# Experts 14 and 15 summed on TensorE, and the gathered rows of token tiles 2 and 3 added on GpSimd

### What is the reference?

```python
def reference(x, ...):
    for i in range(DEPTH):                      # DEPTH = 2
        h = _rms_norm(x, mix_norm_g[i])
        x = x + (neighborhood_attention if i % 2 == 0 else differential_attention)(h, ...)
        h = _rms_norm(x, ffn_norm_g[i])
        x = x + hierarchical_moe(h, ...)

def hierarchical_moe(h, wr_g, br_g, wr_e, br_e, w_gate, w_up, w_down):
    g_p, g_idx = lax.top_k(softmax(xt @ wr_g + br_g), 1)
    e_l, e_idx = lax.top_k(e_in, TOP_K_INNER)   # two experts of the chosen group
    gate = softmax(e_l) * g_p
    ...
        hid = silu(xb @ w_gate[e]) * (xb @ w_up[e])
        return hid @ w_down[e]
    ...
    y = zeros.at[slot_tok].add(ys * slot_w[:, None])
```

### What does the change do?

Experts 0 to 13 go by `y_rows` as before, but ScalarE multiplies their rows by the gate of each slot while it copies them out of PSUM. The slots' gates come from eight small matmuls in bank 7. A slot of expert 14 or 15 is pointed at one row of zeros. The eight gathers start once the rows of expert 13 are written and the gate projection of expert 15 is done; VectorE adds those of token tiles 0 and 1 to `x`, GpSimd those of tiles 2 and 3. The results of experts 14 and 15 stay in SBUF, split in a high and a low part, and TensorE adds them up per token tile with two selection matrices (`picks`); VectorE adds that sum from PSUM to `x`. The loads of two of the three first weight chunks of layer 1 are issued later, since they share the ring with the gathered rows.

```diff
@@ gpsimd
+                pool.wait_ge(slots_ready, layer + 1)
+                pool.wait_ge(unit_used, nth(GATE, NE - 1) + (UNITS * layer + 2))
+                pool.wait_ge(y_written, 16 * GATHERED * (layer + 1) + 16)
+                for t in range(TT):
+                    for a in range(2):
+                        pool.indirect_dma_start(y_got(layer, t, a), None, y_rows,
...
+                for t in range(2, TT):
+                    pool.wait_ge(y_loaded[t], 32 * (layer + 1))
+                    link(pool.tensor_tensor(x[:, t, :], x[:, t, :], y_got(layer, t, 0), ALU.add))
+                    pool.tensor_tensor(x[:, t, :], x[:, t, :], y_got(layer, t, 1), ALU.add).then_inc(early_added_pool, 1)
...
-                pool.wait_ge(slots_ready, layer + 1)
-                pool.wait_ge(y_written, 16 * NE * (layer + 1) + 16)
-                for t in range(TT):
-                    for a in range(2):
-                        pool.indirect_dma_start(y_got_of[layer][:, t, a, :], None, y_rows,
...
                 if layer == 0:
                     norm(2)
@@ scalar
+                def y_high(i, at):
+                    e = GATHERED + i
+                    act.wait_ge(unit_used, nth(DOWN, e) + (done + 2))
+                    for n in range(2):
+                        act.activation(rounded(y_part(i, 0)[:, n * CH:(n + 1) * CH]), bank(at + n), ACT.Copy,
+                                       scale=slot_gate[:, e:e + 1]).then_inc(y_copied, 1)
...
-                results(NE - 2)
-                act.wait_ge(unit_used, done + UNITS)
...
+                y_high(0, 2)
+                if layer == 0:
+                    w_high(1, 0, 0)
+                    w_high(1, 0, 1)
+                y_high(1, 6)
@@ vector, ahead of expert 0 (the gates were computed after the slots before)
+                for a in range(2):
+                    dve.tensor_tensor(gate_hot[a], e_hot[a], bc(gate[:, a], NE), ALU.mult).then_inc(hits_ready, 1)
                 unit_low(UP, 0, 0, 0)
+                xT_lower(0)
                 unit_low(UP, 0, 0, 1)
-                xT_lower(0)
+                full(7)
+                dve.tensor_copy(slot_gate, bank(7, NE)).then_inc(slot_gate_ready, 1)
...
                 expert(0, 0, first=True)
+                for i in range(2):
+                    dve.tensor_tensor(picks[i], iota.unsqueeze(1).to_broadcast([P, TT, P]), bc(tok_from[:, i], P),
+                                      ALU.is_equal).then_inc(hits_ready, 1)
@@ vector, at the end of a layer
+                early_add(0)
+                early_add(1)
+                y_low(0, 2)
+                y_low(1, 6)
...
+                last_add(0)
+                last_add(1)
+                if layer == 0:
                     w_low(1, 0, 0)
+                    norm(2, 0)
+                last_add(2)
+                if layer == 0:
+                    hT_low(1, 0)
+                    norm(2, 1)
+                last_add(3)
...
@@ sync
                 if layer == 0:
-                    for s in range(3):
-                        load(1, s, qkv_use(1, s, 0), cols(qkv_w[1], s), KD)
+                    load(1, 0, qkv_use(1, 0, 0), cols(qkv_w[1], 0), KD)
...
+                if layer == 0:
+                    sp.wait_ge(early_added, 2)
+                    sp.wait_ge(early_added_pool, 2)
+                    load(1, 1, qkv_use(1, 1, 0), cols(qkv_w[1], 1), KD)
+                    sp.wait_ge(chunk_done[0], qkv_use(1, 0, 0))
+                    load(1, 2, qkv_use(1, 2, 0), cols(qkv_w[1], 2), KD)
@@ tensor
-                down(NE - 1, 1, first=True, to=4)
+                down(NE - 1, 1, first=True, to=6)
...
+                def add_up(i, t):
+                    pe.wait_ge(y_split, 4 * layer + 2 * i + 2)
+                    for part in range(2):
+                        for n in range(2):
+                            ins = pe.matmul(bank(SUM_BANK[t] + n), picks[i][:, t, :], rounded(y_part(i, part)[:, n * CH:(n + 1) * CH]),
+                                            start=i == 0 and part == 0, stop=i == 1 and part == 1)
...
+                for t in range(3):
+                    add_up(0, t)
+                for t in range(3):
+                    add_up(1, t)
+                add_up(0, 3)
+                add_up(1, 3)
```

More of the change, by code:

```diff
@@ L36 @@
 EPS = 1e-6
-N_PARAM = 16
+N_PARAM = 17
 HIGHEST = 3e38
@@ L43 @@
 FAR_ROW = 1 << 20
+GATHERED = NE - 2
+ZERO_ROW = GATHERED * P
 TILE_COLS = P // ROWS
@@ L153, in further_dve @@
     return 2 * q + (ROWS_LISTED + 1 + ("xT", "hid").index(step))
+OVER_ADDED = ROWS_LISTED + 2 * NE * MORE
 def further_pe(q, step):
@@ L283, in build @@
         beyond = cut(2, TT)
+        slot_gate = cut(NE)
+        tok_last, tok_from = cut(2), cut(2, TT)
+        gate_hot = [e_logit, chosen]
         def view(name):
@@ L315, in build @@
         hits = [hits_all[:, a] for a in range(2)]
-        y_last = xg
+        hits_over = [rounded(first_hi[:, 1024 + 512 * a:1536 + 512 * a]).rearrange("p (t n) -> p t n", t=TT) for a in range(2)]
+        picks = [rounded(first_hi[:, 512 * i:512 * i + 512]).rearrange("p (t n) -> p t n", t=TT) for i in range(2)]
+        SUM_BANK = (0, 4, 2, 6)
         rsum_rows = first_hi[:, 0:SEQ]
@@ L335, in spent_ring @@
             return ring[:, a:a + 6, :].rearrange("p a n -> p (a n)")
-        y_got_of = [spent_ring(layer)[:, 0:8 * D].rearrange("p (t a n) -> p t a n", t=TT, a=2) for layer in range(2)]
+        over_got_of = [spent_ring(layer)[:, 0:8 * D].rearrange("p (t a n) -> p t a n", t=TT, a=2) for layer in range(2)]
         w_over_of = [spent_ring(layer).rearrange("p (s n) -> p s n", s=3) for layer in range(2)]
@@ L347, in raw_unit, with y_got, y_part @@
             return ring[:, at + b, :]
+        def y_got(layer, t, a):
+            at = chunk_base(layer) + ODD_PLACE[GATE] if a else 6 - chunk_base(layer) + 2 * UP
+            return ring[:, at:at + 2, :].rearrange("p a (t n) -> p (a t) n", n=D)[:, t, :]
+        def y_part(i, part):
+            return down_hi[:, i, part * D:(part + 1) * D]
         def hi_unit(kind, b, e):
@@ L470, in w_hi_of @@
         def w_hi_of(layer, c, b):
+            if layer == 1 and c == 0:
+                return ring[:, 10 + b, :]
             return early_w(layer) if c == 6 and b == 0 else w_hi[:, b]
@@ L497, in load @@
                 for b in halves:
-                    if layer and use == per_layer[s] + 1:
-                        sp.wait_ge(unit_used, nth(s, NE - 2) + b + 1)
+                    if layer and s == 0 and use == per_layer[s] + 1:
+                        sp.wait_ge(unit_used, nth(GATE, NE - 2) + b + 1)
                     sp.dma_start(half_chunk(layer, s, b).rearrange("p (k n) -> p k n", k=k // 2),
@@ L612, in _ @@
                 if layer == 0:
-                    for s in range(3):
-                        load(1, s, qkv_use(1, s, 0), cols(qkv_w[1], s), KD)
+                    load(1, 0, qkv_use(1, 0, 0), cols(qkv_w[1], 0), KD)
                 with sp.If(fullest(sp, layer) > P):
                     sp.wait_ge(unit_used, UNITS * (layer + 1))
+                    sp.wait_ge(early_added, 2 * (layer + 1))
+                    sp.wait_ge(early_added_pool, 2 * (layer + 1))
                     with sp.Fori(0, NE) as e:
@@ L733, in _ @@
                 link(pool.memset(xg, 0.0))
+                if layer == 0:
+                    pool.dma_start(y_rows[ZERO_ROW:ZERO_ROW + 1], xg[0:1, :]).then_inc(table_written, 16)
+                    pool.wait_ge(table_written, 64)
                 pool.wait_ge(h_written, 16 * TT * (layer + 1))
@@ L765, in _ @@
                     pool.wait_ge(mo[layer].y_written, 16 * NE * MORE + 16)
+                    pool.memset(over_got_of[layer], 0.0).then_inc(mo[layer].one, 1)
+                    pool.wait_ge(mo[layer].one, NE * MORE + 1)
                     for t in range(TT):
                         for a in range(2):
-                            pool.indirect_dma_start(y_got_of[layer][:, t, a, :], None, y_over, bass.IndirectOffsetOnAxis(
+                            pool.indirect_dma_start(over_got_of[layer][:, t, a, :], None, y_over, bass.IndirectOffsetOnAxis(
                                 ap=slot_over[:, a * TT + t:a * TT + t + 1], axis=0),
@@ L895, in _ @@
                 else:
[L896 to L901, removed]
+                    for t in range(TT):
+                        act.wait_ge(x_done, t + 1)
+                        square(t)
+                        if t:
+                            turned(t - 1)
+                    turned(TT - 1)
                 act.wait_ge(h_ready, TT * (2 * layer + 1))
@@ L1113, in expert @@
                     hidT_high(e)
+                    if first:
+                        act.wait_ge(slot_gate_ready, layer + 1)
                     unit_high(DOWN, e, odd, free=None if first else True)
@@ L1126, in _ @@
                 hidT_high(NE - 1)
-                results(NE - 2)
-                act.wait_ge(unit_used, done + UNITS)
[L1129 to L1132, removed]
```

(103 more changed lines are left out.)

39 lines of the change are left out of this document (20 added, 19 removed).

### What did one profiled run look like?

The page is one execution under the profiler, slowest core; times in us unless marked ns, Lnnn a source line. Parts: engine busy times, 40 slices in busy tenths (PEclk is TensorE's granted clock), DMA queues, the critical chain, the costliest instruction groups (busy, mean ns, idle before and its releaser), DMA issues.

```text
span 1288.9 us, 16854 instructions
## 1 busy us (share of the span) xinstructions
PE 1153.5 (89%) x5788; PEld 928.6 (72%) x5788; DVE 852.5 (66%) x1021; ACT 735.9 (57%) x937; POOL 239.7 (19%) x227
## 2 busy tenths in 40 slices
PE   5999999895999999999299997888967999999991
PEld 4878766584778888888288885556866788888881
DVE  4333266535698998886633317988446998888983
ACT  4433366525487788785334325666253878787760
POOL 3503564001111110010500161222011111001102
PEclk9999999896899999999599998999968999999996
DMA  9532232174799999999421320000836999999956
GB/s 307 162 132 94 92 104 72 67 264 153 251 353 397 391 394 387 390 387 332 164 82 66 131 94 28 31 29 3 323 132 215 347 395 391 392 386 382 388 199 229
DMA packets 131571, 294.32 MB, mean 228 GB/s; under 512 B 14408, under 2 KB 20696, under 8 KB 131520
## 3 DMA queue, kind: packets, MB, share of 16 engines
q1 hardware_dynamic: 113552, 253.57, 54.7%
q10 hardware_dynamic: 10928, 22.73, 4.6%
q0 software_dynamic: 7040, 17.34, 4.1%
HBM read 278.37 MB, written 23.62 MB: 234 GB/s over the span
## 4 chain that ended last, share of the span: by engine, by line
PE 82%; DVE 7%; issue 4%; ACT 3%; DMA 3%; POOL 1%; SPq 0%; DVEq 0%; POOLq 0%; ACTq 0%
PE psum L1666 27%; PE psum L1984 27%; PE psum L2009 13%; PE psum L1969 2%; PE psum L1787 2%; PE psum L1686 1%; DVE h L1355 1%; PE psum L1759 1%; PE psum L1771 1%; PE psum L1992 1%; PE psum L1867 1%; PE psum L1640 1%; POOL ring L779 1%; PE psum L1693 1%; PE psum L1851 1%
## 5 line engine op out<-in xcount | busy, mean ns | idle before, releaser
L1984 PE MATMUL psum<-ring_rounded,work_rounded 128*128 128x512 f32 x512 | 201.3, 393 | 0.0
L1666 PE MATMUL psum<-work_rounded,hT_rounded 128*128 128x512 f32 x480 | 189.9, 396 | 1.8 <-DVE ring_rounded L1181 1.8
L1666 PE MATMUL psum<-work_rounded,h_rounded 128*128 128x512 f32 x448 | 176.3, 393 | 0.0
L1666 PE MATMUL psum<-ring_rounded,hT_rounded 128*128 128x512 f32 x416 | 163.7, 394 | 0.0
L2009 PE MATMUL psum<-down_hi_rounded,work_rounded 128*128 128x512 f32 x480 | 156.1, 396 | 0.0
L1429 DVE TENSOR_TENSOR ring_rounded<-ring,down_hi_rounded 128x2048 fp32r<-128x2048 f32 x60 | 134.8, 2289 | 31.1 <-ACT down_hi_rounded L1059 31.1
L1181 DVE TENSOR_TENSOR ring_rounded<-ring,work_rounded 128x2048 fp32r<-128x2048 f32 x30 | 68.9, 2299 | 123.4 <-ACT work_rounded L821 123.4
L1429 DVE TENSOR_TENSOR ring_rounded<-ring,h_rounded 128x2048 fp32r<-128x2048 f32 x64 | 143.8, 2289 | 0.7 <-ACT h_rounded L1059 0.7
L1429 DVE TENSOR_TENSOR ring_rounded<-ring,hT_rounded 128x2048 fp32r<-128x2048 f32 x64 | 143.8, 2286 | 0.0
L1059 ACT ACTIVATE h_rounded<-ring 128x2048 fp32r<-128x2048 f32 x64 | 119.1, 1917 | 3.6 <-DMA h_rows<-h 3.6
L821 ACT ACTIVATE work_rounded<-ring 128x2048 fp32r<-128x2048 f32 x30 | 57.3, 1915 | 107.6 <-PE psum L1666 103.5
(11 more groups left out here) (195 smaller groups left out, 2063.0 us busy)
## 6 DMA issues: line engine op xcount, KB each, us to landing
ring<-in_moe_w_gate SPq DMA_DIRECT2D x64, 1024.0 KB, 10.6
ring<-in_moe_w_up SPq DMA_DIRECT2D x64, 1024.0 KB, 12.8
ring<-in_moe_w_down SPq DMA_DIRECT2D x64, 1024.0 KB, 12.7
y_rows<-work ACTq DMA_DIRECT2D x32, 512.0 KB, 6.9
ring<-in_na_w_qkv SPq DMA_DIRECT2D x12, 1024.0 KB, 9.8
ring<-in_diff_w_qkv SPq DMA_DIRECT2D x12, 1024.0 KB, 7.9
ring<-in_na_w_o SPq DMA_DIRECT2D x4, 1024.0 KB, 6.3
h_rows<-h ACTq DMA_DIRECT2D x8, 512.0 KB, 4.9
```

Source lines behind the costliest of these rows:

```text
L1666: ins = pe.matmul(bank(b0 + t), rounded(l), rounded(r[:, k, :]), start=b == 0 and k == 0 and n == 0, stop=b == 1 and k == 3 and n == 2)
L1984: ins = pe.matmul(bank(to), rounded(l[:, k, :]), rounded(r), start=k == 0 and n == 0, stop=k == KD - 1 and n == 2)
```

### What were the times without the change?

| | |
|---|---|
| median of three runs | 1292.49 us (1290.2 to 1293.25) |
| the profiled execution's own time | 1290.71 us |
| its span | 1288.9 us |
| busy share PE, DVE, ACT, POOL | 89%, 66%, 57%, 19% |
| chain that ended last: PE, DVE, issue, DMA | 82%, 7%, 4%, 3% |
| granted TensorE clock, mean | 0.95 of full speed |
| 620 to 635 us: PE busy, DMA share | 0.57 us of 15, 0.60 to 0.89 |
| 1265 to 1288.9 us: PE busy | 0 us |

### What was expected?

TensorE was taken to bound the kernel through the experts but stand still at each layer's end; 15 us (layer 1) plus 11 (layer 0) minus 4 (VectorE) gave 22 us less, 1270.5 us, 8 times in 10 between 1262 and 1281.

### Did it help?

The edit saved 0.92% of the run time.

The changed kernel took 1280.20 us in the median of four runs (1280.0 to 1280.92), the kernel before 1292.56 us in four (1290.2 to 1293.25): the ratio is 0.9908 with a 95% interval of 0.9893 to 0.9923, so 12.4 us less. The profiled execution took 1280.23 us, its span is 1278.4 us, 10.5 us less than the span before.

What follows compares the result with a forecast made beforehand.

Steps and rivals of the forecast that it cites:

- 15 us less at the end of layer 1: End of layer 1: with gathers started earlier, the end falls near 1274 us instead of 1288.9, 15 us earlier.
- 11 less at the end of layer 0: End of layer 0: layer 1's transposes begin near 627 us instead of 638.1, 11 us earlier.
- 4 more on VectorE: Ahead of and in expert 0: slots' gates and selection matrices cost VectorE about 2 us a layer, 4 in all.
- The mechanism of the forecast: Both layer ends: gathers start about one and a half experts earlier, shortening TensorE's standstills of 25.6 and 27.3 us.
- The start near 1245: Layer 1: expert 15's gate projection, which releases the gathers, is done near 1245 us, about 5 us before 1250.3.
- issued by 1257, and the last is there by about 1262: Layer 1: eight gathers at some 1.3 us each issued by 1257, the last landed by about 1262, landing up to 8.
- the 6 of the forecast: End of layer 1: GpSimd's adds done near 1268 us; last add and output then bring the end near 1274.
- GpSimd is the longer arm: End of layer 1: GpSimd's four adds of about 2.3 us, 9 us in a row, finish last, near 1268.
- its 627 us: End of layer 0: the transposes of layer 1 were expected near 627 us, against 638.1 before.
- I expect the adds done near 623: End of layer 0: GpSimd's adds, ahead of its norm of tile 0, are done near 623 us.
- 3 us for twelve such matmuls: End of layer 1: twelve selection matmuls remain behind the last expert matmul and take 3 us.
- The risk that was named: Both layers: VectorE work and stalled layer 1 weight loads cost over 15 us each, about 1298 us; slower 0.03.

### Why was the prediction right or wrong?

The prediction said 1270.5 us (1262 to 1281), as 15 us less at the end of layer 1, 11 less at the end of layer 0 and 4 more on VectorE. The time was 1280.2 us: faster, by 12.4 us instead of 22, and inside the range by only 0.8 us.

**The main cause of the 12.4 us is the early start of the gathers.** They begin at 603.8 and 1246.7 us, before the last down projection is through, instead of 617.6 and 1266.1, behind it and the write of its rows. With that start alone moved behind the last down projection the kernel took 1301.9 us, 21.7 more than the changed kernel and 0.7% more than the kernel before. So the rest of the change by itself, in this order of work, gains nothing: experts 14 and 15 summed on TensorE and the gates multiplied in ScalarE's copies are what lets the gathers start early, and no run shows them to be a gain of their own. The mechanism of the forecast holds; two of its terms were too large.

**End of layer 1: forecast 15 us, measured 11.1** (from the first copy of expert 15's result out of PSUM to the end of the span, 27.2 us before and 16.2 after). The start near 1245 us was nearly right (1246.7). The step that failed is "issued by 1257, and the last is there by about 1262": an issue was priced at 1.3 us, from the mean before, but the eight took until 1262.3 (and with up to 8 us of landing behind 1257, the forecast's own figures allowed 1265). The first three stretched to 2.6, 1.9 and 2.9 us beside VectorE's subtractions of 2.3 us, and the last to 1.9 beside its adds; with the gathers behind all of VectorE's subtractions the eight took 10.3 us instead of 15.6. The rows of tile 2 landed at 1264.1, and GpSimd's four adds of 2.38 us (2.3 were forecast, from the 1150 ns for 512 elements) ended at 1273.9 instead of 1268. What follows them, the last add and the output, took 4.5 us and not the 6 of the forecast. That GpSimd is the longer arm there was right, but only just: with its adds left out this stretch fell from 16.2 to 14.6 us, and to 11.7 when VectorE also made the low part of expert 14's result first. The Trainium skill has, in "GPSIMD Engine Reference", section "Performance versus the Vector engine", 4497 ns for an fp32 add of 2048 elements; half of it, 2.25 us, is an estimate for 1024, and this trace has 2.38.

**End of layer 0: forecast 11 us, measured 5.0** (from the first copy of expert 15's result to the first projection of layer 1, 27.6 us before and 22.6 after). Part of the miss is a row read wrongly: the forecast counted its 11 us from 638.1, where it took the transposes of layer 1 to begin, but that row is the second token tile, and the first tile's transposes began at 634.4. Counted from there, its 627 us stand for 7.4 us. In the changed kernel they began at 633.1, so 1.3 us earlier; since it had reached expert 15's result 3.8 us later (616.3 instead of 612.5), they gained 5.1 us behind that result.

The rest is the step that only GpSimd's adds stand in the way ("I expect the adds done near 623"). They ended at 628.5, and a second arm ended with them: VectorE makes the low part of expert 14's result only after the rows of tile 1, which landed at 616.2; TensorE stood idle from 616.3 to 620.2 and then did the selection sums at a granted clock of 0.50, the lower of its two levels, until 624 us. The first sum was ready for VectorE at 626.4, 6.2 us later. For the end of layer 1 the forecast had 3 us for twelve such matmuls; sixteen stand ahead of the first sum, since those of expert 14 also come behind the last down projection, and in layer 1 they took 3.9 us at a granted clock of 1.00. With the low part of expert 14 put first, twelve of them followed that projection at once, in 3.0 us and at 1.00; the first sum came 5.0 us earlier and the stretch did not shorten (24.2 against 22.6 us); with GpSimd's adds left out it did not either (22.6); with both it fell to 17.6. So the order of VectorE's queue and the adds in front of GpSimd's norm hold it together. The gathers also started only 12.5 us ahead of expert 15's result, against 15.5 in layer 1, since the write of expert 13's rows took 7.75 us to land and there 4.75. In layer 0 it stood beside the loads of layer 1's first weights; that they are the reason was not tested.

**VectorE's small operations: forecast 4 us, measured 3.4** (1.2 in layer 0 and 2.2 in layer 1, between the list of rows and expert 15's result). The size was right. Not all of it is VectorE's: 0.7 and 0.8 us are a later first matmul of expert 0, which waits behind TensorE's matmuls for the slots' gates (3.60 us, mostly hidden by the gather of expert 0's rows).

**Not in the sum: the clock at the router of layer 0.** The profiled execution lost 2.6 us there, 6.66 instead of 4.06 us for the same 32 matmuls: the granted clock was 0.59 from 297 to 299 us and 0.50 behind it, while before the change it was 1.00 until 302. With the same code ahead of it, five of six profiled kernels with the change had 6.66 us and one 3.98. Whether the change makes the early fall likelier isn't settled. The medians differ by 12.4 us and the spans of the two profiles by 10.5, since the profile of the kernel before is one of its shorter executions (1290.71 us in a range of 1290.2 to 1293.25).

**GpSimd's share in the adds brings nothing.** With VectorE doing all of them the kernel took 1277.5 us, ratio 0.9879 (0.9860 to 0.9899) against 0.9908 (0.9893 to 0.9923), and the two stretches at the ends of the layers stayed within 0.5 us of the changed kernel. In layer 0 VectorE otherwise waits 5.0 us for the first selection sum, and its four adds of 1.24 us fit in there. The risk that was named, gathers and adds of GpSimd that crawl beside VectorE and hold back its norm, is real for the gathers' issue, which grew by 5.3 us in layer 1; the adds kept their 2.38 us in the changed kernel, and the whole came to a few microseconds and not 28.

### What carries over to other kernels?

When a change takes the longest wait out of a boundary, list what else ends near the same time, each queue followed in its own order: two arms of equal length hide each other, and only a run that shortens both shows what either is worth. Work handed to GpSimd is priced from rows that stand beside the VectorE instructions it will really run beside, not from its mean: in layer 0 of the kernel before, two gathers beside subtractions already took 2.94 and 1.90 us to issue, while the shortest in that group took 0.99. A row from which a gain is counted is checked to be the first of its kind, and not the piece that happens to lie on the chain. And a difference of a few microseconds between two profiles is first looked for in stretches that the edit doesn't touch; here the granted clock alone moved the router by 3 us.

### What did the runs show of the hardware?

GpSimd and VectorE shut each other out for whole instructions when VectorE reads two SBUF operands. With the low part of expert 14's result made first, an add of GpSimd took 4.38 instead of 2.38 us behind a subtraction of VectorE that had itself waited for GpSimd's add before (3.33 instead of 2.28). GpSimd's first operation of the norm, of one column, took 2.10 us in the changed kernel (at 628.92 us), beside such a subtraction, and 0.19 us in that other kernel (at 631.69), where VectorE was idle. A gather's issue took up to 2.93 us beside them and 0.99 us without, and 1.87 us beside two of VectorE's adds of gathered rows, which also read two SBUF operands. VectorE's low parts of the results of experts 14 and 15, with one operand in PSUM (0.68 us each), kept their time beside GpSimd's adds, and those kept theirs. The Trainium skill, "SBUF — State Buffer", section "Who interferes with whom", calls this an exclusive lock on the shared port pair, and says that a VectorE instruction with two SBUF inputs contends with a GpSimd instruction that reads SBUF. These runs agree with that rule for GpSimd's add and its one-column operation. For a gather the same section expects otherwise, as it infers that a VectorE `tensor_tensor` leaves the generation of descriptors alone; here the issue grew from 0.99 to 2.93 us beside one, and the measurement decides.
